# A mixer loop re-timed: new order over five blocks, merged softmax steps, projections moved into the loop

### What does this kernel compute?

```python
ua, va, q, k, v, gb, gc, hc = split(h @ w_in)
ya = gelu(ua) * (tril(w_sgu) @ layer_norm(gelu(va)) + b_sgu)   # per 128-row chunk
s  = (q @ k.T) / 8 - slope * dist                              # 8 heads, 128 queries x 256 keys
m  = maximum(max(s), sink)
p  = exp(s - m);  yb = (p @ v) / (sum(p) + exp(sink - m))
z  = gc * hc;  yc = gb * (z[t-2]*w0 + z[t-1]*w1 + z[t]*w2)     # causal width-3 convolution
x  = x + rms(concat(rms(ya), rms(yb), rms(yc)) @ w_out)
```

### Which lines change?

- `PERIOD` goes from 12.86 to 11.69, and the offsets of a block now run to 57.96 instead of 38.26, so that up to five blocks are in flight; the two halves of the output projection become two steps (`O1`, `O`).
- One reduction takes the (negated) maxima of all 8 heads from one tensor over four banks, instead of two reductions of 4 heads; the small steps behind it, and those behind the values, are done once for 8 heads instead of twice for 4.
- The residual addition (`C`), the sink difference (`ES`) and one multiply of the convolution (`CV`) go from VectorE to GpSimd; the copy `U` goes from ScalarE to VectorE.
- The layer norm of v is done for all blocks ahead of the loop, on VectorE; before, three of its four pairs were in the loop, with their tensor-tensor steps on GpSimd.
- k and q of the second half of the rows (five units of 8 matmuls) become fillers in the loop. All four fillers of the first half are placed ahead of the first scores.
- The first two gate/up units of the next stage (four groups of 8 matmuls) are emitted in the end of the loop.
- Half of the output weights are loaded into two tiles of their own.

The diff, cut to its core (`DUM` is 0 everywhere, so `warm` adds nothing):

```diff
...
-PERIOD = 12.86
-OFF = {"S": 1.58, "M0": 1.6, "M1": 1.62, "E0": 3.86, "G": 4.73, "W0": 5.9, "E1": 7.1, "P0": 8.11, "Q0": 8.89, "P1": 8.91,
-       "Q1": 8.93, "V0": 9.06, "V1": 9.08, "W1": 9.19, "W2": 9.21, "N": 9.23, "Y": 11.54, "T1": 16.12, "U": 16.22, "O": 17.82,
-       "A": 20.18, "B": 22.75, "C": 26.35, "D": 29.29, "F": 32.33, "T2": 36.29, "H": 38.26}
-ON = {"Q0": "dve", "Q1": "dve", "W0": "dve", "U": "act", "H": "act", "C": "dve", "LN": "pool"}
-FILL0, FZ, FC, FLN, FLNP = -0.95, 3.47, 3.90, 9.34, 16.69
+PERIOD = 11.69
+OFF = {"S": 0.0, "M": 2.03, "E0": 4.52, "E1": 7.45, "P0": 9.31, "P1": 9.77, "Q0": 10.14, "Q1": 13.03, "G": 15.66, "W0": 16.49,
+       "V": 17.99, "W": 19.2, "N": 21.25, "Y": 23.38, "T1": 26.59, "U": 28.64, "O1": 30.66, "L0": 34.47, "O": 35.59, "L1": 37.15,
+       "L2": 37.17, "A": 38.6, "L3": 39.52, "B": 40.89, "C": 42.32, "D": 45.38, "F": 55.13, "X0": 55.18, "X1": 55.23,
+       "T2": 57.23, "H": 57.96}
+ON = {"Q0": "dve", "Q1": "dve", "U": "dve", "H": "act", "C": "pool", "LN": "dve", "ES": "pool", "CV": "pool", "SE": 1}
+DUM = {"P0": 0, "P1": 0, "T1": 0, "T2": 0}
+FILL0, FILLQ, FQ, FILL1, FS, FZ, FC = -8.05, 8.00, 1.96, 22.00, 1.55, 2.50, 1.62
...
+BK = {"P0": 0, "P1": 1, "G": 0, "T1": 1, "T2": 0}
...
-                    seq += [("in", l, j) for j in range(8)] + [("out", l, j) for j in range(4)]
+                    seq += [("in", l, j) for j in range(8)] + [("out", l, j) for j in range(2)]
...
+        def first(self, f, gu, held=0):
+            if gu == 0:
+                self.held.append(ws.get(("gu", self.l, self.i, f), held=held))
+            self.mms(f, 0, self.held[f], dbs.items[f], (gu,))
+
+        def first_ev(self, f):
+            if self.AR is None:
+                self.open()
+            self.ev(f, 0, dbs.items[f])
+            self.early[f] = True
+            dbs.i = 2
...
+        G_ = nextgate.pop() if nextgate else Gate(s)
+        if G_.AR is None:
+            G_.open()
...
+        held = G_.held
+        while len(held) < lead:
+            held.append(ws.get(("gu", l, i, len(held)), held=len(held)))
...
+            if f not in G_.early:
+                G_.unit(f, 0, held[f])
...
-        def LN(bl):
...
+        def LNa(bl):
...
+            k.I("dve", lambda e: e.reduce_sum(out=s1_, in_=x, axis=AX.X), reads=vr, writes=[sR])
+            ts(mean, s1_, 1.0 / 64, ALU.mult, [sR], [sR])
+            lt(x, x, mean.unsqueeze(2).to_broadcast([P, n, 64]), ALU.subtract, [sR] + vr, vr)
+            act(t3, x, AF.Square, vr, [sqR])
+
+            def rest():
+                k.I("dve", lambda e: e.reduce_sum(out=s2_, in_=t3, axis=AX.X), reads=[sqR], writes=[sR])
+            return rest
+
+        def LNd():
+            for P, lo, hi in ((128, 0, 32),) + (((64, 32, 36),) if B else ()):
+                act(sl[0:P, 108 + lo:108 + hi], sl[0:P, 72 + lo:72 + hi], AF.Ln, slRs + [epsR], [lnR], scale=1.0 / 64, bias=epsb[0:P, 0:1])
+                act(sl[0:P, 144 + lo:144 + hi], sl[0:P, 108 + lo:108 + hi], AF.Exp, [lnR], [lnR], scale=-0.5)
+
+        def LNe(bl):
+            P = psize(bl[0])
+            vr, x = [vrR[b] for b in bl], v3(bl)
+            (s1_, mean, s2_, lnv, rs), n = cols(bl)
+            lt(x, x, rs.unsqueeze(2).to_broadcast([P, n, 64]), ALU.mult, [lnR] + vr, vr)
...
+        lnq = []
         for b in blks:
             PT(b)
-        if B:
-            LN([8])
-        LN([0, 1])
+            if b % 2 == 0 and b < 8 and b >= 2 and lnq:
+                lnq.pop(0)()
+            if b == 8:
+                lnq.append(LNa([8]))
+            elif b % 2 == 1:
+                lnq.append(LNa([b - 1, b]))
...
+        s34 = [ws.get(("in", l, 3 + j), held=1 + j) for j in range(2)]
+
+        def kq(j, c, out, dreg):
+            off, w, bl = cks[c]
+            st, o = (s2, 128) if j == 0 else (s34[(j - 1) // 2], (j - 1) % 2 * 128)
+            proj(out[:, 0:w], dreg, st, o, off, w, bl)
+            if j == 0:
+                acp(kT[:, 128 + off:128 + off + w], out[:, 0:w], [dreg], [kR[1 + c]])
+            elif j % 2:
+                acp(qT[:, j - 1, off:off + w], out[:, 0:w], [dreg], [qR[j - 1][c]], scale=0.125)
+            else:
+                ts(qT[:, j - 1, off:off + w], out[:, 0:w], 0.125, ALU.mult, [dreg], [qR[j - 1][c]])
...
-        for ci in range(4):
-            if ci % 2 == 0:
-                st = ws.get(("in", l, 3 + ci // 2))
-            d, dr = dbs.next()
-            for c, (off, w, bl) in enumerate(cks):
-                proj(d[:, off:off + w], dr[c], st, (ci % 2) * 128, off, w, bl)
-            if ci % 2 == 0:
-                acp(qT[:, ci, :], d.ap(), dr, qR[ci], scale=0.125)
-            else:
-                ts(qT[:, ci, :], d.ap(), 0.125, ALU.mult, dr, qR[ci])
...
+        for j in range(5):
+            if j % 2 == 0:
+                d, dr = dbs.next()
+            kq(j, 0, d[:, (j % 2) * 512:(j % 2) * 512 + 512], dr[j % 2])
+
+            if j == 2:
+                while lnq:
+                    lnq.pop(0)()
+                LNd()
+        for bl in ([[8]] if B else []) + [[0, 1], [2, 3], [4, 5], [6, 7]]:
+            LNe(bl)
...
+        xout = [(kc.rearrange("p b s -> p (b s)"), kcR), (vc.rearrange("p b s -> p (b s)"), vcR)]
+
+        def load_xout(j):
+            k.dma("pool", xout[j][0], w_out[l, 2 + j], writes=[xout[j][1]], grp=(kcG, vcG)[j])
...
-            ts(av, zz[2], wc[2], ALU.mult, zr, [aR])
+            k.I(ON["CV"] if c < 2 else "dve", lambda e: e.tensor_single_scalar(out=av, in_=zz[2], scalar=wc[2], op=ALU.mult), reads=zr, writes=[aR])
...
-            def M(self, kv):
-                dd, q0, sa, saR, se, seR = self.dd, self.q0, self.sa, self.saR[kv], self.se, self.seR[kv]
-                o, p = kv * 4, 8 + kv * 4
-                k.I("dve", lambda e: e.tensor_reduce(out=sa[:, o:o + 4], in_=dd[kv][0].ap().rearrange("p (h j) -> p h j", h=4)[:, :, q0:256],
-                    axis=AX.X, op=ALU.max), reads=dd[kv][1], writes=[saR])
-                tt(sa[:, o:o + 4], sa[:, o:o + 4], skh[:, o:o + 4], ALU.max, [saR, prmR], [saR])
-                ts(sa[:, p:p + 4], sa[:, o:o + 4], -1.0, ALU.mult, [saR], [saR])
-                tt(se[:, o:o + 4], skh[:, o:o + 4], sa[:, o:o + 4], ALU.subtract, [saR, prmR], [seR])
+            def M(self):
+                q0, sa, saR, se, seR = self.q0, self.sa, self.saR, self.se, self.seR
+                k.I("dve", lambda e: e.tensor_reduce(out=sa[:, 0:8], in_=psum[:, 0:2048].rearrange("p (h j) -> p h j", h=8)[:, :, q0:256],
+                    axis=AX.X, op=ALU.max, negate=True), reads=scR, writes=[saR])
+                tt(sa[:, 8:16], sa[:, 0:8], nskh, ALU.min, [saR, prmR], [saR])
+                k.I(ON["ES"], lambda e: e.tensor_tensor(out=se.ap(), in0=skh, in1=sa[:, 8:16], op=ALU.add), reads=[saR, prmR], writes=[seR])
 
             def E(self, kv):
                 q0 = self.q0
                 for hp in range(4):
                     h = kv * 4 + hp
-                    act(self.P_[:, h, q0:256], self.dd[kv][0][:, hp * 256 + q0:hp * 256 + 256], AF.Exp, [self.dd[kv][1][hp // 2], self.saR[kv]],
+                    act(self.P_[:, h, q0:256], dbs.items[kv][0][:, hp * 256 + q0:hp * 256 + 256], AF.Exp, [dbs.items[kv][1][hp // 2], self.saR],
                         [self.PR[kv]], bias=self.sa[:, 8 + h:9 + h])
-                act(self.se[:, kv * 4:kv * 4 + 4], self.se[:, kv * 4:kv * 4 + 4], AF.Exp, [self.seR[kv]], [self.seR[kv]])
+                if kv == ON["SE"]:
+                    act(self.se.ap(), self.se.ap(), AF.Exp, [self.seR], [self.seR])
...
-            def W(self, j):
-                if j == 0:
-                    self.sd, self.sdR = sDs.next()
-                    self.yb, self.ybR = ybs.next()
-                    self.ya, self.yaR = yas.next()
-                    wg(self)
-                    return
-                kv = j - 1
-                d, dr = self.vbank[kv]
-                sd, sdR = self.sd, self.sdR
-                o4 = d[:, 0:260].rearrange("p (h c) -> p h c", h=4)
-                o, p = kv * 4, 8 + kv * 4
-                tt(sd[:, o:o + 4], o4[:, :, 64], self.se[:, o:o + 4], ALU.add, [dr, self.seR[kv]], [sdR])
-                k.I("dve", lambda e: e.reciprocal(out=sd[:, p:p + 4], in_=sd[:, o:o + 4]), reads=[sdR], writes=[sdR])
-                tt(self.yb[:, kv * 256:kv * 256 + 256].rearrange("p (h c) -> p h c", h=4), o4[:, :, 0:64],
-                   sd[:, p:p + 4].unsqueeze(2).to_broadcast([128, 4, 64]), ALU.mult, [dr, sdR], [self.ybR])
-                ybank.free(self.vbank[kv])
+            def V(self):
+                self.vbank = [ybank.next(kv) for kv in range(2)]
+                for kv in range(2):
+                    d, dr = self.vbank[kv]
+                    for hp in range(4):
+                        for kb in range(self.q0 // 128, 2):
+                            mm(d[:, hp * 65:hp * 65 + 65], self.PT[:, kv, kb * 4 + hp, :], vat[:, self.b + kb, kv, :], kb == self.q0 // 128, kb == 1,
```

(127 more changed lines are left out.)

182 lines of the change are left out of this document (85 added, 97 removed).

### What did one profiled run look like?

The page is one execution under the profiler, slowest core; times in us unless marked ns, Lnnn a source line. Parts: engine busy times, 40 slices in busy tenths (PEclk is TensorE's granted clock), DMA queues, the critical chain, the costliest instruction groups (busy, mean ns, idle before and its releaser), DMA issues.

```text
span 5708.0 us, 82977 instructions; the slowest of 8 cores (5685.1 to 5708.0 us)
## 1 busy us (share of the span) xinstructions
PE 5140.9 (90%) x29656; PEld 2451.6 (43%) x29656; DVE 2073.0 (36%) x3422; ACT 1902.3 (33%) x4389; POOL 475.5 (8%) x734
## 2 busy tenths in 40 slices
PE   7978999699987999789996899967999869998799
PEld 3434444344443444344443444433444334444344
DVE  2263223612254222622236322355232462323722
ACT  2353313513244223523234322335232351323521
POOL 1011010110000010110100001010100001010010
PEclk9989999899998999899998999988999879999799
DMA  8316371163513552164621435232543316252061
GB/s 151 50 34 100 51 122 34 34 115 59 83 39 63 82 98 46 30 109 108 110 51 26 82 63 99 36 62 52 94 68 63 66 27 109 44 98 55 12 104 47
DMA packets 133603, 396.10 MB, mean 69 GB/s; under 512 B 14416, under 2 KB 18128, under 8 KB 133072
## 3 DMA queue, kind: packets, MB, share of 16 engines
q0 software_dynamic: 115872, 333.58, 36.1%
q1 hardware_dynamic: 17328, 57.19, 3.5%
HBM read 714.43 MB, written 17.97 MB: 128 GB/s over the span
## 4 chain that ended last, share of the span: by engine, by line
PE 78%; DVE 9%; ACT 6%; issue 3%; DMA 3%; POOL 0%; DVEq 0%; ACTq 0%; SPq 0%; POOLq 0%
PE p L433 76%; ACT sb_junk L441 2%; PE p L438 2%; ACT sb_t L441 2%; DVE sb_WD L447 1%; ACT sb_WD L441 1%; DVE sb_t L447 1%; DMA o_kn<-sb_WD 1%; DVE sb_WD L444 1%; DVE sb_BIG L444 1%; DVE sb_X L492 1%; DMA sb_X<-xin 1%; DVE sb_t L911 1%; DMA o_kv<-sb_WD 1%; DVE sb_t L444 1%
## 5 line engine op out<-in xcount | busy, mean ns | idle before, releaser
L433 PE MATMUL p<-sb_H,sb_t 128*128 128x512 bf16 (+1 forms) x15840 | 2897.2, 346 | 70.2 <-ACT sb_BIG L441 45.9
L433 PEld LDWEIGHTS p<-sb_H,sb_t 128*128 128x128 bf16 x15840 | 1344.6, 99 | 1598.1 <-issue 144.6
L433 PE MATMUL p<-sb_WD,sb_BIG 128*128 128x512 bf16 (+2 forms) x6052 | 1315.2, 377 | 4.0 <-DVE sb_WD L454 4.0
L444 DVE TENSOR_TENSOR sb_BIG<-p,sb_t 128x512 bf16<-128x512 f32 (+3 forms) x920 | 535.3, 596 | 2047.0 <-PE p L433 1977.9
L441 ACT ACTIVATE sb_t<-p 128x512 f32<-128x512 f32 (+1 forms) x920 | 479.9, 523 | 2039.5 <-PE p L433 2021.9
L433 PEld LDWEIGHTS p<-sb_WD,sb_BIG 128*128 128x128 bf16 (+1 forms) x6052 | 586.5, 99 | 686.0 <-issue 9.6
L447 DVE SCALAR_TENSOR_TENSOR sb_tmp<-p,sb_t,sb_gP 128x1024 f32<-128x1024 f32 (+1 forms) x204 | 261.3, 1281 | 725.3 <-ACT sb_t L441 725.3
L441 ACT ACTIVATE sb_junk<-p 128x1024 bf16<-128x1024 f32 (+1 forms) x204 | 209.2, 1026 | 641.3 <-PE p L433 641.0
L433 PE MATMUL p<-sb_t,sb_WD 128*128 128x512 bf16 (+1 forms) x1088 | 348.8, 490 | 78.2 <-ACT sb_WD L441 66.0
L107 POOL DMA_DIRECT2D sb_t<-w_gu x352 | 191.1, 544 | 2449.2 <-PE p L433 2389.9
L447 DVE SCALAR_TENSOR_TENSOR sb_t<-sb_X,sb_t,sb_gN 128x1024 bf16<-128x1024 f32 (+1 forms) x204 | 261.5, 1282 | 329.6 <-ACT sb_t L441 326.6
(11 more groups left out here) (90 smaller groups left out, 2187.6 us busy)
## 6 DMA issues: line engine op xcount, KB each, us to landing
sb_t<-w_gu POOLq DMA_DIRECT2D x352, 512.0 KB, 6.4
sb_WD<-w_dn POOLq DMA_DIRECT2D x176, 512.0 KB, 8.4
sb_t<-w_in POOLq DMA_DIRECT2D x64, 512.0 KB, 6.1
sb_t<-w_out POOLq DMA_DIRECT2D x32, 512.0 KB, 6.3
sb_gN<-gn SPq DMA_DIRECT2D x24, 512.0 KB, 5.4
sb_gP<-gn SPq DMA_DIRECT2D x24, 512.0 KB, 7.0
sb_X<-xin SPq DMA_DIRECT2D x16, 512.0 KB, 8.3
yo<-sb_X SPq DMA_DIRECT2D x16, 512.0 KB, 2.6
```

Of the source, the lines that this page charges most:

```text
L433: k.I("pe", lambda e: e.matmul(out, lhsT=lhsT, rhs=rhs, start=start, stop=stop), reads=reads, writes=writes)
L444: k.I("dve", lambda e: e.tensor_tensor(out=out, in0=in0, in1=in1, op=op), reads=reads, writes=writes)
```

### How fast was the old version?

| | before |
|---|---|
| median of 3 executions (lowest, highest) | 5709.36 us (5707.01, 5876.59) |
| profiled execution: time, span of its slowest core | 5709.56 us, 5708.0 us |
| spans of the eight cores | 5685.1 to 5708.0 us |
| busy share over the span: TensorE (PE), VectorE (DVE), ScalarE (ACT), GpSimd (POOL) | 90%, 36%, 33%, 8% |
| granted TensorE clock, mean of a core | 0.946 to 0.949 |

### Did it help?

The edit saved 3.5% of the run time.

The changed kernel took 0.9647 of the time of the kernel before, with a 95% interval of 0.9605 to 0.9688: 5508 us by the median of before, 5709.36 us. The profiled execution took 5502.08 us; its slowest core's span fell from 5708.0 to 5500.2 us, and the cores' granted TensorE clock rose from 0.946-0.949 to 0.970-0.973. Some executions were slowed on one die; all ratios leave these out, and where a run had too few others, the median core span of its undisturbed die is given, to be set beside 5491 us for the changed kernel (up to 5505 us in other executions) and 5700 us for the kernel before (5691 to 5714 us).

The account below looks back on a forecast made before the run. The prediction took the loop to be bound by VectorE's work together with waits in the in-order queues; 24 - 9 + 7 - 2 = 20 us per mixer, 160 us for eight, gave 5555 us, range 5475 to 5665.

Parts of the forecast that it names:

- The period: Mixer loop: average time per block falls from 16.9 to 13.5 us, so seven periods save 24 us.
- that sum: VectorE's work per block: residual addition (1.22 us) and about six small operations leave, a 0.69 us copy comes: 1.7 us less.
- That step: Mixer loop: the residual addition leaves VectorE for GpSimd, taking 1.22 us per block from VectorE.
- Bound by VectorE's work together with waits: Mixer loop: no engine full, VectorE busiest at 16.9 of 20 us; its work and in-order queue waits set the time.
- The small operations: Mixer loop, per block: about six small operations of some 0.2 us each leave VectorE.
- The first scores: Ahead of the loop: hardly move; 8.7 us of k and q leave, 7 us of convolution come, layer norm may cost 2.
- the sum itself: Saving per mixer: 24 - 9 + 7 - 2 = 20 us.
- The tail: Loop's end: the last block's chain, interleaved with four others and a slower GpSimd addition, grows from 36 to about 45 us.
- The 32 matmuls of the next stage: Loop's end: 32 matmuls of the next stage are done inside the last block's chain, worth 7 us per mixer.
- The multiplication by eight: Whole kernel: the 20 us saved per mixer, times eight mixers, give 160 us.
- The way to slower: Mixer loop: merged maximum and five chained blocks keep period near 17 us, tail grows 15; about 5790 us; slower chance 0.13.

### Why was the prediction right, and where its reasons were not?

**The main cause.** The time fell by 3.5% because the first four periods of each mixer's loop (from one block's scores to the next block's) became shorter: over the eight mixers they took 674 us before and 480 us after, 194 us less. The later periods fell by 56 us, from 403 to 347 us, and the loops' ends, from the last scores to the last transposes, where blocks spread over five periods leave more of their last steps, grew by 83 us, from 286 to 369 us. So the loops are 167 us shorter. Most of the rest of the 208 us by which the slowest core's span fell is the next stage's 32 matmuls done inside each loop's end; without them the kernel took 49 us more.

No single part of the change makes the first periods short. With the maxima and values done for 4 heads at a time again they took 544 us, and the kernel 122 us more; with three pairs' layer norm back in the loop also 544 us, and the kernel 46 us more. With all operations as changed, but the order of before, the kernel took 1.0296 of the time before instead of 0.9647, so the changed operations gain only together with the new order. What the order is worth by itself is not shown. With the residual addition and one copy also returned to their old engines, the old order ended at a median core span of 5685 us (5700 before), and the new order with only the addition returned at 5463 and 5472 us on the two dies. These are some 220 us apart. The first four periods make 214 us of it (699 against 485 us), while the later periods, 37 us longer, and the loops' ends, 57 us shorter, more than cancel. But in the first periods the old order also waited 55 us for output weights and met fillers dated for the new one. The rival, an old order with weights and fillers placed for it, was not run. Also taken back singly under the new order, k and q ahead of the loop cost some 20 to 30 us, and the addition on VectorE saved some 20 us. The single costs do not add up to a total, since they act on the same periods.

**The period.** The prediction put a block at 13.5 us instead of 16.9 us on average. In the first mixer it is (413.7 - 321.0) / 7 = 13.2 us. The number was right, partly by luck: of the 3.4 us less only 1.7 us of VectorE's work were counted out, and of the two savings in that sum the addition was worth nothing and the merged operations more than was put down (both below). It also hides where the gain lies: four periods early in the loop fell from 76.0 to 55.1 us, the three late ones only from 42.7 to 37.6 us. VectorE's busy time in the early part went from 55.6 to 31.8 us; it lost the layer norm, a part of the convolution, and steps that the longer offsets leave for the end.

**The reason given for the period.** The prediction took the residual addition, 1.22 us a block, off VectorE. That step failed. GpSimd's addition runs beside VectorE's pre-norm multiply, which has two inputs in SBUF and then takes 2.29 us instead of 1.28. With the addition back on VectorE the kernel took 0.9612 of the time before, not more than the 0.9647 with it on GpSimd. The section "Who interferes with whom" of the Trainium skill's page "SBUF — State Buffer" says that a VectorE instruction with two SBUF inputs contends with a GpSimd instruction that reads SBUF, and that the port pair they share is an exclusive lock. This trace agrees within 0.2 us: a multiply that started 0.95 us into the addition of 2.36 us took 2.49 us, and waiting out the rest of the addition (1.41 us) before its own 1.28 us would make 2.69.

**"Bound by VectorE's work together with waits."** Only half of this stands. Late in the loop VectorE is busy 17.4 of 20 us, but in a period of 12.8 us what counts is the work between two of its steps: from the copy of the transposes to the multiply that frees the single output bank, 8.4 us. Then output matmuls and transposes take 4.4 us, in which VectorE idles 0.82 us. (In an earlier period, with TensorE's granted clock at 1.00 instead of 0.60, that part was 3.5 us and VectorE filled it.) With the pre-norm multiply moved ahead of that freeing step, it fell to 1.28 us, and the kernel still became 39 us slower: 9.6 + 4.3 = 13.9 us a period, with VectorE idle 3.15 us. With the maxima split in two the first part was 9.5 us, the second 4.4 us. The Trainium skill's page "Perfetto Trace Analysis", section "Identifying the Most-Contended Engine", says to take the engine with the highest occupancy as the most contended one and to optimize it first. The trace bears this out only in part: occupancy names VectorE, and lengthening its 8.4 us did lengthen the period, but taking the multiply of 2.49 us out of the 4.4 us left them at 4.3 us.

**The small operations.** Merging them was put at six operations of 0.2 us, 1.2 us a block; the run that split maxima and values again lost 122 us, 15 us per mixer or some 1.8 us a block. The late periods grew by 48 us of this, where the maxima stand on the cycle; the first four grew by 64 us (64.6 instead of 55.1 us in the first mixer), and why so much is not shown.

**The start and the tail.** The first scores were to come 0.3 us later by the terms named (8.7 us out, 7 and 2 us in) and came 1.5 us later; the sum itself took 2 us for this, and so counts the layer norm and leaves out the 1.7 us that the other two terms give back. The tail was put at 45 us and is 46.9 us. The 32 matmuls of the next stage were put at 7 us; without them the kernel loses 49 us, 6 us per mixer. These terms were right within 2 us.

**The multiplication by eight.** The first mixer gave what was predicted: 195.7 - 181.9 = 13.8 us and 7 us of the next stage, against 20. The 160 us for all eight fell short of the 208 us of the spans, because the other mixers gave more. In the seventh, which has the sample block as a ninth block, the first scores come 57.8 us into the mixer before and 61.7 us after, the last ones 208.4 and 178.8 us: (208.4 - 57.8) / 8 = 18.8 us a period before, 14.6 us after. The mis-sized term is the factor of eight: half of the mixers have nine blocks and a longer period to begin with, and the loops of these became 20 to 27 us shorter, those of the eight-block mixers 15 to 19 us.

**The way to slower** that was named, queues of five blocks that hold each other up with a longer tail, did not come: the tail grew by 10.7 us, the periods shrank by 26.

### What carries over to other kernels?

Before a loop is explained by one period, sum its parts over all its repetitions: here the late periods showed a clear cycle, but the gain lay in the first four. In a loop of in-order queues look for the cycle that closes over one period: here a single output bank, the matmuls that wait for it and the transposes behind them. Work of the busiest engine that lies beside the cycle costs nothing as long as it ends before the cycle comes round, and work on it counts in full; a run that moves one step across the boundary shows which is which. Before an operation goes to GpSimd, see what VectorE does at that moment: if it reads two SBUF inputs, the time moved may come back. When an order is put back for a test, see that loads and fillers are placed for it too. And weigh a repeated stage by its kinds, not by its first instance.

### What did the runs show of the hardware that was not expected?

VectorE's multiply of two SBUF inputs, 128x1024, took 1.28 us alone and 2.29 us on average beside a GpSimd addition of 128x1024 (2.36 us). In the old order the same addition met another pair of multiplies, 2.75 us instead of 0.88. The eight output matmuls took 1.91 us at a granted clock of 1.00 (2.4 GHz) in some periods of a loop, 3.04 us at 0.60 and 3.42 us at 0.53 (close to the lower level, 1.2 GHz) in others, each time behind a wait of TensorE of 0.9 to 1.0 us. The granted clock over the loop was 0.81 of full speed before and 0.91 after, while TensorE's busy share of it rose from 68 to 75% (105.8 of 154.9 and 104.9 of 139.5 us), and 40 more recorded matmuls fitted into the same busy time.
